# Gated linear attention: the decay chain kept in the logits' bank, exponentials in two banks, Silu in the gates' eviction

### Which function is being tuned?

```python
proj = h @ w_in
q, k, v, g, r = jnp.split(proj, ...)                # 512, 512, 1024, 1024, 32 columns
log_a = jax.nn.log_sigmoid(r_dir @ w_up + b_up) / 16 # for each direction
b = jnp.cumsum(log_a, axis=3)                        # within a chunk
q_dec = q * jnp.exp(b)
k_inv = k * jnp.exp(-b)
att = jnp.where(mask, q_dec @ k_inv.T, 0.0)
...                                                  # states from chunk to chunk
o = rmsnorm(o_f + o_b, norm_w) * jax.nn.silu(g)
out = o @ w_out
```

### Which lines change?

VectorE's chain (`cumulate`) works in place in the logits' bank instead of in two SBUF tiles; the middle column of each chunk is first copied to four columns of `stat`. The two wide exponentials are written to banks 2 and 3, and `operands` multiplies from there. The exponentials of a direction wait for the operands of the direction before. Evictions of the gates apply Silu directly, and the Silu passes behind them are gone. The key turns wait for all operands, and the wait for the last evictions moves from before the key turns to before the first scores.

```diff
--- before.py
+++ after.py
@@ -554,7 +554,6 @@
         gl_state = sem("gl_state")
         gl_sum = sem("gl_sum")
         gl_out = sem("gl_out")
-        lg_free = sem("lg_free")
         lg_bank = sem("lg_bank")
         gl_opnd = sem("gl_opnd")
         gl_soft = sem("gl_soft")
@@ -649,6 +648,7 @@
         R_BANK = {3: 2, 2: 3, 1: 0, 0: 1}
 
 
+        EXP_BANKS = (2, 3)
         KEY_BANK = 2
         ATT_BANKS = (3, 4)
         OUT_BANKS = (5, 6)
@@ -664,7 +664,7 @@
             def logits(h):
                 for d in range(2):
                     if h:
-                        pe.wait_ge(lg_free, 2 * h + d - 1)
+                        pe.wait_ge(gl_scan, 2 * h + d - 1)
                     nc.tensor.matmul(PS[d][:, :], wup[32 * d:32 * d + 16, h * P:(h + 1) * P], r1[32 * d:32 * d + 16, d, :],
                                      start=True, stop=True).then_inc(lg_bank, 1)
 
@@ -674,10 +674,9 @@
             for h in range(GLA_H):
                 logits(h)
                 pe_n_pass(pe, at, hT_hi, hT_lo, KD, 1)
-            pe.wait_ge(n_free, at.njob)
 
             def turn_keys(h, d):
-                pe.wait_ge(gl_opnd, 2 * h + d + 1)
+                pe.wait_ge(gl_opnd, 2 * GLA_H)
                 if 2 * h + d:
                     pe.wait_ge(gl_key_in, 2 * h + d)
                 for i in range(GLA_STEPS):
@@ -686,9 +685,10 @@
                 mm.then_inc(gl_key, 1)
 
             def scores(h):
-                pe.wait_ge(gl_opnd, 2 * h + 2)
                 if h:
                     pe.wait_ge(gl_att, h)
+                else:
+                    pe.wait_ge(n_free, at.njob)
                 for d in range(2):
                     for t in range(TT):
                         c = slice(t * P, (t + 1) * P)
@@ -700,7 +700,7 @@
                 if h:
                     pe.wait_ge(gl_sum, 2 * h)
                 else:
-                    pe.wait_ge(lg_free, 2 * GLA_H)
+                    pe.wait_ge(gl_scan, 2 * GLA_H)
                 for i in range(GLA_STEPS):
                     for d in range(2):
                         mm = nc.tensor.matmul(PS[KV_BANKS[i]][:, d * 256:d * 256 + 256], kiN[:, d, i, :],
@@ -770,8 +770,10 @@
                     nc.scalar.activation(bb[:, d, :], bb[:, d, :], ACT.Ln, bias=1.0).then_inc(gl_soft, 1)
                 for d in range(2):
                     a.wait_ge(gl_scan, 2 * h + d + 1)
-                    nc.scalar.activation(qd[:, h, d, :], la[:, d, :], ACT.Exp, scale=1.0 / 16)
-                    nc.scalar.activation(ki[:, h, d, :], la[:, d, :], ACT.Exp, scale=-1.0 / 16)
+                    if 2 * h + d:
+                        a.wait_ge(gl_opnd, 2 * h + d)
+                    nc.scalar.activation(PS[EXP_BANKS[0]][:, :], la[:, d, :], ACT.Exp, scale=1.0 / 16)
+                    nc.scalar.activation(PS[EXP_BANKS[1]][:, :], la[:, d, :], ACT.Exp, scale=-1.0 / 16)
                     nc.scalar.activation(dch[:, h, d, :], dlog[:, h, d, :], ACT.Exp, scale=1.0 / 16).then_inc(gl_exp, 1)
 
             def projected(nbs, first):
@@ -779,14 +781,11 @@
                 for nb, t in n_results(a, at, KD, nbs):
                     nb += first
                     dst = (v1 if nb < 2 else g1)[:, t, (nb % 2) * 512:(nb % 2) * 512 + 512]
-                    nc.scalar.activation(dst, PS[4 + t][:, :], ACT.Copy).then_inc(n_free, 1)
+                    nc.scalar.activation(dst, PS[4 + t][:, :], ACT.Copy if nb < 2 else ACT.Silu).then_inc(n_free, 1)
 
             for h in range(GLA_H):
                 decays(h)
                 projected(1, h)
-            a.wait_ge(n_free, at.njob)
-            for t in range(TT):
-                nc.scalar.activation(g1[:, t, :], g1[:, t, :], ACT.Silu)
 
             def key_in(h, d):
                 a.wait_ge(gl_key, 2 * h + d + 1)
@@ -862,16 +861,17 @@
                 if h:
                     v.wait_ge(gl_exp, n - 1)
 
-                nc.vector.tensor_scalar(la[:, d, :], PS[d][:, :], PR(("gla_b_f", "gla_b_b")[d], h), 0.0,
-                                        ALU.add, ALU.min).then_inc(lg_free, 1)
-                v.wait_ge(lg_free, n + 1)
-                ch.link(nc.vector.tensor_tensor(la[:, d, :], la[:, d, :], bb[:, d, :], ALU.subtract))
+                z = PS[d][:, :]
+                ch.link(nc.vector.tensor_scalar(z, z, PR(("gla_b_f", "gla_b_b")[d], h), 0.0, ALU.add, ALU.min))
+                ch.link(nc.vector.tensor_tensor(z, z, bb[:, d, :], ALU.subtract))
                 ways = slice(None) if d == 0 else slice(None, None, -1)
-                ch.link(nc.vector.tensor_tensor_scan(out=bb[:, d, ways], data0=C("reset128"), data1=la[:, d, ways],
+                ch.link(nc.vector.tensor_tensor_scan(out=z[:, ways], data0=C("reset128"), data1=z[:, ways],
                                                      initial=0.0, op0=ALU.mult, op1=ALU.add))
-                b, centred = chunks(bb[:, d, :]), chunks(la[:, d, :])
+                b, centred = chunks(z), chunks(la[:, d, :])
                 m, e = GLA_MID[d], GLA_END[d]
-                ch.link(nc.vector.tensor_tensor(centred, b, b[:, :, m:m + 1].broadcast_to([P, S // GLA_C, GLA_C]), ALU.subtract))
+                middle = stat[:, 128 + 4 * d:132 + 4 * d].unsqueeze(2)
+                ch.link(nc.vector.tensor_copy(middle, b[:, :, m:m + 1]))
+                ch.link(nc.vector.tensor_tensor(centred, b, middle.broadcast_to([P, S // GLA_C, GLA_C]), ALU.subtract))
                 here, onward = (slice(0, GLA_STEPS), slice(1, GLA_STEPS + 1))[::1 if d == 0 else -1]
                 nc.vector.tensor_tensor(dlog[:, h, d, :].unsqueeze(2), centred[:, here, e:e + 1], b[:, onward, m:m + 1],
                                         ALU.add).then_inc(gl_scan, 1)
@@ -879,9 +879,9 @@
             def operands(h, d):
 
                 v.wait_ge(gl_exp, 2 * h + d + 1)
-                nc.vector.scalar_tensor_tensor(out=qd[:, h, d, :], in0=q1[:, h, :], scalar=GLA_SCALE, in1=qd[:, h, d, :],
+                nc.vector.scalar_tensor_tensor(out=qd[:, h, d, :], in0=q1[:, h, :], scalar=GLA_SCALE, in1=PS[EXP_BANKS[0]][:, :],
                                                op0=ALU.mult, op1=ALU.mult)
-                nc.vector.tensor_tensor(ki[:, h, d, :], k1[:, h, :], ki[:, h, d, :], ALU.mult).then_inc(gl_opnd, 1)
+                nc.vector.tensor_tensor(ki[:, h, d, :], PS[EXP_BANKS[1]][:, :], k1[:, h, :], ALU.mult).then_inc(gl_opnd, 1)
 
             def backward_scores(h):
```

### Where does the old version spend its time?

One profiled execution on the slowest core, in us unless ns is written; L12 is line 12 of the kernel. 1 busy time (PEld: TensorE's weight loads), 2 busy tenths in 40 slices (PEclk: granted clock), 3 DMA queues, 4 the chain that ended last, 5 costly groups with the idle time before them and its releaser, 6 DMA issues.

```text
span 1706.2 us, 17000 instructions; the slowest of 8 cores (1695.5 to 1706.2 us)
## 1 busy us (share of the span) xinstructions
PE 1507.8 (88%) x6708; PEld 1128.7 (66%) x6708; DVE 815.5 (48%) x1145; ACT 428.9 (25%) x751; POOL 1041.9 (61%) x543
## 2 busy tenths in 40 slices
PE   6989899999999999979999999999999998623555
PEld 5767777888888887756778888888767765300001
DVE  1089533566056613877046631664243531565553
ACT  3224532222012202257042210221132521201000
POOL 5767326788788875760558887888726410356662
PEclk9999999999999999999999999999999999856556
DMA  5322102233333332210235333333233369689996
GB/s 160 99 74 75 50 15 86 87 96 92 97 99 99 99 99 72 77 50 1 64 100 159 98 99 99 99 94 95 84 100 113 98 221 332 210 288 325 319 323 224
DMA packets 60287, 216.29 MB, mean 127 GB/s; under 512 B 7120, under 2 KB 8016, under 8 KB 59952
## 3 DMA queue, kind: packets, MB, share of 16 engines
q1 hardware_dynamic: 38880, 141.58, 27.5%
q0 software_dynamic: 18432, 67.12, 12.2%
q10 hardware_dynamic: 2896, 6.52, 1.3%
HBM read 214.79 MB, written 0.26 MB: 126 GB/s over the span
## 4 chain that ended last, share of the span: by engine, by line
PE 71%; DVE 11%; DMA 7%; ACT 4%; issue 3%; POOL 2%; another core or an unknown queue 1%; POOLq 0%; DVEq 0%; ACTq 0%
PE bank L384 34%; PE bank L425 24%; PE bank L1035 2%; DMA XN<-in_peer_u,ro_experts 2%; PE bank L1357 2%; DMA w_hi_spent<-in_peer_v,ro_experts 1%; DMA hT_lo_spent<-in_peer_u,ro_experts 1%; DVE gla_b L870 1%; DMA expert_rows_a<-in_peer_v,ro_experts 1%; DVE gla_la L874 1%; DVE hT_lo L493 1%; DVE gla_la L868 1%; DVE XN L528 1%; PE bank L1027 1%
## 5 line engine op out<-in xcount | busy, mean ns | idle before, releaser
L2162 POOL TENSOR_TENSOR w_hi<-w_raw,zero 128x1024 fp32r<-128x1024 f32 x202 | 389.3, 1927 | 450.5 <-PE bank L425 271.2
L2164 POOL TENSOR_TENSOR w_lo<-w_raw,w_hi 128x1024 fp32r<-128x1024 f32 x202 | 506.7, 2508 | 15.9
L384 PE MATMUL bank<-hT_hi,w_hi 128*128 128x512 f32 x848 | 331.7, 391 | 2.3 <-DVE hT_lo L493 2.3
L384 PE MATMUL bank<-hT_lo,w_hi 128*128 128x512 f32 x848 | 330.5, 390 | 0.0
L384 PE MATMUL bank<-hT_hi,w_lo 128*128 128x512 f32 x848 | 330.4, 390 | 0.0
L384 PEld LDWEIGHTS bank<-hT_hi,w_hi 128*128 128x128 f32 x848 | 159.5, 188 | 37.8 <-issue 4.0
L384 PEld LDWEIGHTS bank<-hT_hi,w_lo 128*128 128x128 f32 x848 | 159.6, 188 | 33.3
L384 PEld LDWEIGHTS bank<-hT_lo,w_hi 128*128 128x128 f32 x848 | 159.6, 188 | 33.1 <-issue 0.2
L425 PE MATMUL bank<-w_hi,hT_hi 128*128 128x512 f32 x416 | 166.3, 400 | 10.2 <-ACT gla_v L782 5.8
L425 PE MATMUL bank<-w_lo,hT_hi 128*128 128x512 f32 x416 | 164.7, 396 | 0.0
L425 PE MATMUL bank<-w_hi,hT_lo 128*128 128x512 f32 x416 | 163.9, 394 | 0.0
(11 more groups left out here) (427 smaller groups left out, 2030.0 us busy)
## 6 DMA issues: line engine op xcount, KB each, us to landing
w_raw<-in_weights SPq DMA_DIRECT2D x202, 512.0 KB, 3.5
tail_ring<-in_tail_weights SPq DMA_DIRECT2D x27, 512.0 KB, 8.9
hT_hi_spent<-in_tail_weights SPq DMA_DIRECT2D x10, 512.0 KB, 12.1
hT_lo_spent<-in_tail_weights SPq DMA_DIRECT2D x10, 512.0 KB, 12.5
w_raw<-in_tail_weights SPq DMA_DIRECT2D x9, 512.0 KB, 9.6
w_hi_spent<-in_tail_weights SPq DMA_DIRECT2D x7, 512.0 KB, 12.4
w_lo_spent<-in_tail_weights SPq DMA_DIRECT2D x5, 512.0 KB, 12.3
X<-in_x ACTq DMA_DIRECT2D x4, 512.0 KB, 10.4
```

The source lines that it names most:

```text
L384: mm = nc.tensor.matmul(bank[:, 0:n], w[:, s, k * P:(k + 1) * P], h[:, k, 0:n], start=(k == 0 and i == 0), stop=(k == KD - 1 and i == 2))
L2162: nc.gpsimd.tensor_tensor(w_hi[:, s, :], w_raw[:, s, :], zeros, ALU.add).then_inc(w_hi_done, 1)
L2164: nc.gpsimd.tensor_tensor(w_lo[:, s, :], w_raw[:, s, :], w_hi[:, s, :].bitcast(F32), ALU.subtract).then_inc(w_split, 1)
```

### What were the times without the change?

| | before |
|---|---|
| time, median of 3 runs | 1712.26 us (1708.9 to 1752.33) |
| the profiled execution's own time | 1708.07 us |
| its span, slowest core | 1706.2 us |
| PE busy | 1507.8 us (88%) |
| POOL busy | 1041.9 us (61%) |
| DVE busy | 815.5 us (48%) |
| ACT busy | 428.9 us (25%) |
| clock granted to TensorE, by core | 0.925 to 0.936 |

### What was expected?

Bound by a vector-scalar relay, not matmuls: 76.7 + 92 + 4.5 = 173.2 us to the products against 191.48, 18 us less. 1712 - 18 = 1694, taken as 1693 us; range 1684 to 1704 us.

### Did it help?

Change in run time: -1.7%.

The changed kernel took 1679.95 us (median of 6 runs, 1677.86 to 1683.73) beside 1710.62 us for the kernel before in the same rounds. The ratio is 0.9834 with a 95% interval of 0.9816 to 0.9852: some 28 us less (25 to 31).

A forecast was written before the change was run, and what follows sets the result against it.

The forecast's parts named there:

- The bound of the stage: First logits to first products, 114.8 us: bound by a vector-scalar relay, not matmuls; TensorE has some 92 us to do.
- The chain's length in the bank: VectorE's decay chain: six links of 0.75, 0.7, 1.25, 0.2, 0.7 and 0.2 us, about 3.9 us instead of some 10.
- A head's decay work ends 16 us after its logits: Exponentials, operands and again both add about 5.5 us; the work ends inside a pass of 23 us, so TensorE never waits for evictions.
- The Silu's 3.90 us leave the chain, its loads lie in slack: Gates' Silu, 3.90 us on the chain, goes into existing evictions; its three more table loads lie in slack.
- the prediction's case for a slower kernel: If one-bank operations still stall behind GpSimd: only Silu's 5 us gained, some 3 us added per head, about 1719 us.
- Keys and scores behind the last pass, about 4.5 us: First keys and scores, done ahead during the gates' work before, now stand behind the last pass: about 4.5 us.
- What follows is a serial chain of unchanged work and should keep it: Behind the start of the products: unchanged serial work keeps the 18 us gain, 1712 - 18 = 1694 us.
- The base and the range: Whole kernel: 18 us off a base of 1712 us, taken as 1693 us, range 1684 to 1704 us.

### Why was the prediction right in its mechanism and wrong in its range?

The main cause of the measured gain is that VectorE's decay chain no longer reads two operands from SBUF while GpSimd splits weights there. Before, VectorE and ScalarE handed each head's decays to and fro more slowly than TensorE's pass of the same head took, so TensorE waited. With the chain in the logits' bank the time from the first logits to the first products fell from 114.8 to 96.1 us (means of eight cores). With the chain in the bank and the Silu in the eviction but the exponentials still in SBUF it was 95.9 us, so moving the exponentials adds nothing; with everything but the Silu moved it was 99.9 us. The chain is thus worth 14.9 of the 18.7 us, and the Silu 3.8 us on top of it. No run moved the chain alone.

Single operations show what holds the chain up. Here are GpSimd's instruction that makes a low part and VectorE's sum on three columns, with both operands in SBUF in the kernel before (core 3), and with one of them in a bank in the changed kernel (core 1); start us, us:

```profile
91.20 2.72 POOL L2164 TENSOR_TENSOR w_lo<-w_raw,w_hi 128x1024 fp32r<-128x1024 f32 x1
91.70 2.23 DVE L876 TENSOR_TENSOR stat<-gla_la,gla_b 128x3 f32<-128x3 f32 x1
...
83.04 2.39 POOL L2164 TENSOR_TENSOR w_lo<-w_raw,w_hi 128x1024 fp32r<-128x1024 f32 x1
84.74 0.16 DVE L876 TENSOR_TENSOR stat<-gla_la,bank 128x3 f32<-128x3 f32 x1
```

The first sum ended with GpSimd's instruction, at 93.93 against 93.92 us; the second ran in the middle of one. Core 3 of the kernel before has 48 operations of the relay with two SBUF operands. In 32 of them the operation took longer than its own length (0.16 us for the sum, 1.22 us for the scan, 0.68 or 0.69 us for the others), and all 32 ended that length, less 0.13 to 0.14 us, after the end of a GpSimd instruction: they waited for it to end and then ran. The nine that met GpSimd for less than a tenth of their time all took 0.68 to 0.69 us.

Here are the waits of TensorE before, 60 to 300 us of the span of core 3 (us in total, times, longest). L425 is a matmul of a pass, L685 turns keys, L782 is the eviction of a pass and L793 that of turned keys:

```profile
PE bank L425 <- ACT gla_v L782: 5.8, 1, 5.8
PE bank L685 <- ACT gla_kiN L793: 3.3, 1, 3.3
PE bank L425 <- ACT gla_g L782: 3.0, 1, 3.0
PE bank L685 <- ACT gla_g L782: 2.8, 1, 2.8
```

None of these four is left after. What remains of the waits for an eviction of a pass, in the slowest core, ahead of the first scores, is

```profile
PE bank L695 <- ACT gla_g L784: 0.4, 1, 0.4
```

Step by step:

- **The bound of the stage** (a relay of VectorE and ScalarE, not the matmuls): right. After the change the stage is four passes and four pairs of logits without a gap, 92.25 us from 74.13 to 166.38; the forecast had 92.
- **The chain's length in the bank** (six links, about 3.9 us instead of some 10): right. From one start to the next it is 3.78 us (81.03 to 84.81), with the scan at 1,228 ns and the subtotal of three columns at 158 ns. The Trainium skill ("SBUF — State Buffer", section "Who interferes with whom") has it that a VectorE instruction with two SBUF inputs contends with a GpSimd instruction that reads SBUF, while one with at most one SBUF input, outside the two-port modes, does not. The traces agree in both halves: the product with `k` averaged 1,773 ns from SBUF and 682 ns with the other factor in a bank, with GpSimd busy in either stage.
- **A head's decay work ends 16 us after its logits** in spite of the new waits: right. The second head's logits ended at 98.30 us and its last operand at 114.23 us, before that pass ended at 120.28.
- **The Silu's 3.90 us leave the chain, its loads lie in slack**: right for the changed kernel (putting the passes back costs 3.8 us there). The prediction counted three more table loads; it is two, 12 against 10, since one went with the passes. In the prediction's case for a slower kernel it was wrong: there the Silu was to gain 5 us even with a slow chain. Moved alone it made the stretch 3.0 us longer (4.3 us in the six cores at full clock), with its loads of 1.28 us standing in the relay. Gain and loss of one edit depend on whether the other was made.
- **Keys and scores behind the last pass, about 4.5 us**: 3.6 us (166.38 to 170.01). All in all logits to products was forecast at 96.5 us and is 95.9 in the slowest core.
- **"What follows is a serial chain of unchanged work and should keep it"**: this is the step that failed. It put the change of the stretches behind the products at nothing, and they gave 3.4 us. The work is the same, its speed was not. Before the change TensorE, having sat idle from about 187 to 190 us, did the first products at a granted clock of 0.50 (1.2 GHz) until about 196 us; after the change it came to them busy and at 1.00. Between products and projection this gave 2.7 us. Fillers in the idle time of the unchanged kernel gave 2.4 us there without touching anything else, and the changed kernel with only the Silu passes put back, which make TensorE wait again, lost 2.5 us there. The other 0.7 us lie in the projection, where the clock fell a second time in all eight cores before (0.72 granted between 235 and 241 us in core 3) and in one after; what decides that was not found. "TensorE: Matmul & The Clock Gate" of the Trainium skill ("HAM oscillation — how this bites in real kernels") describes such a loss, waits that throttle TensorE so that the next work starts cold. The traces agree: between 190 and 196 us core 3 got through 14 matmuls at a granted clock of 0.50 before, and through 37 at 1.00 with the fillers in the gap.
- **The base and the range**: 18 us were taken from 1712 us, while the profiled execution that all rows came from had 1708.07 us. From there, with the 22.1 us that the layer really gave, the time would be 1686 us. That is inside the forecast's range of 1684 to 1704 us, and the measured 1680 is not. So the failed step alone does not carry the time out of the range.

What stays open: the ratio stands for 25 to 31 us, and the layer accounts for 22.1. The profiled executions differ by 27.1 us in their own times, of which 4.1 us are in the last stretch; that stretch took 466.0 us in a second profile of the unchanged kernel, so it owes nothing to the change. Why the timed runs as well show 3 us or more beyond the layer is known in part. The mean span of the eight cores was 1694.5 to 1700.0 us in five executions of the kernel before in which no core's mean granted clock lay below 0.925 (1697.6 in the mean, on different chips) and 1672.9 to 1676.0 us in six of the changed kernel (1674.5): 23.1 us apart, close to the layer's 22.1. The slowest core, which is what counts, lay 6.7 us above that mean before and 4.0 us after, which is another 2.7 us. Together that is 25.8 us, the lower end of what the ratio allows. Why the slowest core lies nearer to the others after the change, and what gives the rest, stays open.

### What carries over to other kernels?

Where GpSimd streams through SBUF, a chain of VectorE operations with two SBUF operands each can take two to three times its own length (here some 10 us against 3.8), and a tiny operation thirteen times (2,042 ns against 158); leaving one operand of each in the bank where TensorE put it removed the stall here without touching GpSimd. Move first what the critical relay consists of: operations with slack (here the last multiplications) may go on stalling. When an idle gap of TensorE is closed, add to its length what the matmuls behind it lost at the lower granted clock, and read that from the windows behind the gap.

### What was not expected of the hardware?

- An operation on three columns took 2,042 ns on average before, and 158 ns after: the stall does not depend on how little is read. Each of the eight began while a GpSimd instruction ran (1.9 to 3.2 us long in this stage) and ended with it.
- The scan read its second input from the bank it wrote to, in place and in both directions, and took 1,228 ns in all eight heads and directions, as fast as its two instances on SBUF that were not held up (1.22 us).
- A filler matmul of plain float32 operands made two records, 44 for 22, and took 0.87 us, where one in the projections' type takes 0.228 us.
